# A new timetable for one stage of a hybrid decoder layer: sample step, recurrence, attention, W_out and norms in other slots beside the first FFN

## What was changed

The numbers of stage 0 in the table are others, and each task of it may now have slots of its own for every stage (STAGE_AT), so stages can be drawn together or apart. Stages -1, 1, 2 and 3 keep their numbers (their rows are only written out in another way). No instruction is added or removed; dependencies, banks, buffers and DMAs are made by the same rules.

```
-          0: {"rg": (4, 18), "rstat": 33, "att": (10, 15, 20, 26, 34, 37, 40, 46), "tail": (36, 37, 45, 54),
-              "wout": (42, 44, 51, 59), "n2": (53, 55, 57, 61), "n1": (35, 41, 46, 52), "xres": (23, 24, 25, 38)},
-SMP_SLOT = (*range(2, 27), 30, 31, 32, 36, 37)
-N2S_SLOT = 38
+          0: {"rg": (0, 18), "rstat": 33, "att": (10, 16, 19, 25, 35, 37, 44, 47), "tail": (36, 42, 44, 55),
+              "wout": (42, 47, 51, 62), "n2": (55, 55, 56, 63), "n1": (35, 40, 46, 57),
+              "xres": (26, 30, 23, 38)},
+N2S_SLOT = 40
+SMP_SLOT = (0, 1, 2, 3, 6, 7, 8, 9, 10, 11, 12, 13, 14, 15, 15, 16, 17, 18, 20, 20, 21, 22, 23, 24, 26, 28, 32, 33, 37, 37)
+STAGE_AT = {(0, "att", 1, 0): (0, 1, 3, 4, 5, 5, 7),
...
+            (0, "att", 1, 6): (0, 1, 2, 3, 4, 6, 6),
...
+            (0, "norm", "n1", 2, 1): (1, 2, 3, 7, 9),
...
+            (0, "rg", 1, 2): (0, 1, 2, 3, 4, 5, 6, 7, 8, 9, 10, 12, 12, 14, 15),
...
-        plan.append((start, ATT_AT if name == "att" and args[0] == 3 else range(stages), name, args))
+        at = ATT_AT if name == "att" and args[0] == 3 else range(stages)
+        plan.append((start, STAGE_AT.get((t, name) + args, at), name, args))
...
-        side = [(name, at.index(j - start), *args) for start, at, name, args in plan if j - start in at]
+        side = [(name, k, *args) for start, at, name, args in plan for k, slot in enumerate(at) if j - start == slot]
```

More of the change, by code:

```diff
@@ L129 @@
           "wout": (39, 41, 51, 60), "n2": (53, 55, 57, 62), "n1": (29, 38, 48, 56), "xres": (12, 13, 14, 15)}
-STARTS = {-1: {"kv": 10, "q": 10, "rg": (8, 20), "rstat": 34, "att": (13, 15, 18, 19, 24, 26, 30, 32), "tail": (35, 36, 37, 38),
-               "wout": (40, 41, 42, 43), "n2": (42, 44, 45, 46), "n1": (26, 31, 36, 40), "kv+": 45, "q+": 46},
-          0: {"rg": (4, 18), "rstat": 33, "att": (10, 15, 20, 26, 34, 37, 40, 46), "tail": (36, 37, 45, 54),
[3 rows of a table removed]
-          2: STEADY}
-SMP_SLOT = (*range(2, 27), 30, 31, 32, 36, 37)
@@ L138 @@
-N2S_SLOT = 38
+STARTS = {-1: {"kv": 10, "q": 10, "rg": (8, 20), "rstat": 34, "att": (13, 15, 18, 19, 24, 26, 30, 32),
+               "tail": (35, 36, 37, 38), "wout": (40, 41, 42, 43), "n2": (42, 44, 45, 46),
+               "n1": (26, 31, 36, 40), "kv+": 45, "q+": 46},
+          0: {"rg": (0, 18), "rstat": 33, "att": (10, 16, 19, 25, 35, 37, 44, 47), "tail": (36, 42, 44, 55),
+               "wout": (42, 47, 51, 62), "n2": (55, 55, 56, 63), "n1": (35, 40, 46, 57),
+               "xres": (26, 30, 23, 38)},
+          1: {"kv": 0, "q": 1, "rg": (3, 18), "rstat": 33, "att": (8, 13, 20, 28, 35, 38, 42, 47),
+               "tail": (36, 38, 46, 55), "wout": (44, 46, 54, 61), "n2": (53, 55, 57, 63),
+               "n1": (28, 38, 50, 56), "xres": (12, 13, 14, 15)},
+          2: {"kv": 0, "q": 1, "rg": (4, 16), "rstat": 31, "att": (10, 17, 20, 27, 32, 37, 42, 46),
+               "tail": (34, 35, 45, 54), "wout": (39, 41, 51, 60), "n2": (53, 55, 57, 62),
+               "n1": (29, 38, 48, 56), "xres": (12, 13, 14, 15)}}
@@ L139 @@
+N2S_SLOT = 40
 XSTG_SLOT = 10
 ATT_AT = (0, 1, 2, 3, 4, 7, 8)
+SMP_SLOT = (0, 1, 2, 3, 6, 7, 8, 9, 10, 11, 12, 13, 14, 15, 15, 16, 17, 18, 20, 20, 21, 22, 23, 24, 26, 28, 32, 33, 37, 37)
+STAGE_AT = {(0, "att", 1, 0): (0, 1, 3, 4, 5, 5, 7),
+            (0, "att", 1, 1): (0, 2, 2, 3, 6, 7, 8),
+            (0, "att", 1, 2): (1, 1, 2, 3, 4, 5, 7),
+            (0, "att", 1, 3): (0, 0, 1, 2, 5, 6, 8),
+            (0, "att", 1, 4): (0, 1, 2, 3, 4, 4, 6),
+            (0, "att", 1, 5): (0, 1, 2, 3, 3, 4, 7),
+            (0, "att", 1, 6): (0, 1, 2, 3, 4, 6, 6),
+            (0, "att", 1, 7): (0, 1, 2, 5, 5, 6, 6),
[11 rows of a table added]
+            (0, "rstat", 1): (1, 3, 4),
+            (0, "tail", 1, 1): (0, 1, 2, 3, 3),
+            (0, "tail", 1, 2): (0, 1, 4, 5, 7),
+            (0, "tail", 1, 3): (0, 1, 2, 3, 5),
+            (0, "wout", 1, 0): (0, 1),
+            (0, "wout", 1, 1): (2, 2),
+            (0, "wout", 1, 2): (0, 3),
+            (0, "wout", 1, 3): (0, 1)}
@@ L208, in timetable @@
     plan.sort(key=lambda p: p[0])
+    assert all(start + at[-1] < NSLOT[t] for start, at, name, args in plan), t
     for j in range(NSLOT[t]):
-        side = [(name, at.index(j - start), *args) for start, at, name, args in plan if j - start in at]
+        side = [(name, k, *args) for start, at, name, args in plan for k, slot in enumerate(at) if j - start == slot]
         ffn = [("ffn", j, t)] if 0 <= t < NT else []
```

## The computation

```
xn = rmsnorm(x, g1);  z = xn @ w_in            # x-branch | gelu gate | q | k | v
xc = conv4(xr);  r, i = sigmoid(block_diag(xc))  # recurrence (RG-LRU)
a = exp(-8 r softplus(-lambda));  h_t = a_t h_{t-1} + sqrt(1-a^2) (i xc)
rec = h * gelu(gate)
att = softmax([q k / 8, sink]) v               # self + 128 previous tokens, 8 heads, 2 kv heads
h = x + concat(rmsnorm(rec), rmsnorm(att)) @ w_out
y = h + (silu(hn @ w_gate) * (hn @ w_up)) @ w_down,   hn = rmsnorm(h, g2)
out = rmsnorm(y, g_final)
```

## The kernel as it stood

| | |
|---|---|
| time, median of 3 runs | 817.17 us (816.28 to 919.62) |
| time of the profiled execution | 815.69 us |
| its span, slowest core (0) | 814.2 us; the other cores 805.4 to 814.0 |
| stage 0 on core 0 (first FFN matmul of tile 0 to that of tile 1) | 132.8 to 331.9 us |
| TensorE / VectorE / ScalarE / GpSimd busy, whole span | 90 / 56 / 44 / 24 % |

### Profiler output for the unedited kernel

One profiled execution on the slowest core, in us unless ns is written; L12 is line 12 of the kernel. 1 busy time (PEld: TensorE's weight loads), 2 busy tenths in 40 slices (PEclk: granted clock), 3 DMA queues, 4 the chain that ended last, 5 costly groups with the idle time before them and its releaser, 6 DMA issues.

```text
span 814.2 us, 14790 instructions; the slowest of 8 cores (805.4 to 814.2 us)
## 1 busy us (share of the span) xinstructions
PE 729.2 (90%) x4567; PEld 363.9 (45%) x4650; DVE 455.4 (56%) x915; ACT 357.9 (44%) x654; POOL 194.3 (24%) x376
## 2 busy tenths in 40 slices
PE   1876499988989899999899999999879999999994
PEld 1432345544534445545455555544334444444441
DVE  3687852749348454385556555465746654633333
ACT  5386654493547253356465253357633332210102
POOL 3061621233144342124143122022021011100001
PEclk9995689999799999999999999999999999999998
DMA  8996132785778797489777586467765557745532
GB/s 241 314 229 159 53 113 32 131 173 80 190 131 176 145 204 145 119 203 260 168 165 177 118 220 149 124 192 231 139 162 157 132 126 184 257 137 163 154 117 103
DMA packets 74012, 131.76 MB, mean 162 GB/s; under 512 B 20320, under 2 KB 23552, under 8 KB 73776
## 3 DMA queue, kind: packets, MB, share of 16 engines
q1 hardware_dynamic: 59104, 104.99, 43.8%
q0 software_dynamic: 14832, 25.83, 21.8%
HBM read 127.48 MB, written 28.12 MB: 191 GB/s over the span
## 4 chain that ended last, share of the span: by engine, by line
PE 71%; issue 7%; DMA 6%; ACT 6%; DVE 5%; POOL 3%; SPq 1%; DVEq 0%; POOLq 0%; ACTq 0%
PE FB L603 30%; PE FB L632 15%; PE MB L461 7%; PE MB L572 5%; DMA wf_scr<-WF 3%; PE FB L461 2%; DMA RES<-w_in 2%; DMA PTS<-P 2%; PE FB L621 1%; ACT P L837 1%; DVE XC L1012 1%; PE MB L583 1%; PE MB L453 1%; PE FB L572 1%; ACT L826 1%
## 5 line engine op out<-in xcount | busy, mean ns | idle before, releaser
L603 PE MATMUL FB<-XT,WF 128*128 128x512 bf16 x1371 | 317.5, 380 | 2.4 <-issue 0.5
L603 PEld LDWEIGHTS FB<-XT,WF 128*128 128x128 bf16 x1408 | 134.6, 98 | 159.7 <-issue 7.1
L632 PE MATMUL FB<-WF,FFT 128*128 128x512 bf16 x642 | 152.6, 386 | 2.4 <-issue 1.1
L869 ACT ACTIVATE TH<-FB 128x512 f32<-128x512 f32 x88 | 52.6, 597 | 172.1 <-PE FB L603 169.8
L1098 DVE SCALAR_TENSOR_TENSOR TH<-TH,FB 128x512 f32<-128x512 f32 x88 | 60.3, 685 | 114.1 <-PE FB L603 111.0
L1312 POOL DMA_DIRECT2D WF<-w_ffn x102 | 58.2, 575 | 197.5 <-PE MB L583 52.9
L632 PEld LDWEIGHTS FB<-WF,FFT 128*128 128x128 bf16 x660 | 62.9, 99 | 75.3 <-issue 10.2
L1107 DVE TENSOR_TENSOR RES<-FB,RES 128x512 f32<-128x512 f32 x64 | 42.2, 690 | 63.1 <-PE FB L632 58.4
L461 PE MATMUL MB<-XT,WIN 128*128 128x512 bf16 x315 | 76.6, 385 | 0.7
L1237 POOL TENSOR_SCALAR SM<-SM 128x1 f32<-128x1 f32 (+1 forms) x68 | 17.4, 256 | 230.2 <-ACT JUNK L762 214.9
L1100 DVE SCALAR_TENSOR_TENSOR FFT<-FB,TH 128x512 bf16<-128x512 f32 x88 | 60.9, 692 | 9.4
(11 more groups left out here) (250 smaller groups left out, 869.8 us busy)
## 6 DMA issues: line engine op xcount, KB each, us to landing
WF<-wf_scr SPq DMA_DIRECT2D x162, 256.0 KB, 3.1
WF<-w_ffn POOLq DMA_DIRECT2D x94, 256.0 KB, 6.1
wf_scr<-WF SPq DMA_DIRECT2D x64, 256.0 KB, 6.8
RES<-xp SPq DMA_DIRECT2D x16, 512.0 KB, 8.3
y_p<-RES SPq DMA_DIRECT2D x16, 512.0 KB, 4.9
RES<-w_in SPq DMA_DIRECT2D x14, 512.0 KB, 7.3
XSTG<-xp SPq DMA_DIRECT2D x9, 512.0 KB, 8.0
RES<-w_out SPq DMA_DIRECT2D x8, 512.0 KB, 5.8
```

The costliest lines, as they stand in the source:

```text
L603: ins = e.matmul(FB[ib][:, :], w, XT2[:, c, :], start=(c == 0), stop=(c == 7))
L632: ins = e.matmul(FB[s][:, :], FFT[:, fl * 512 + s * 128:fl * 512 + (s + 1) * 128], w, start=(fl == 0), stop=(fl == HF - 1))
L869: e.activation(TH[:, f % 2, :], FB[2 * fl % 4][:, :], AF.Tanh, scale=0.5).then_inc(*done("th", t, f))
```

## On the chip

Faster: a run takes 1.0% less time than it did.

The changed kernel takes 808.52 us (median of 6 runs, 805.15 to 812.12) against 817.72 (6 runs from 815.51); the ratio of its runs to those of before is 0.990, with a 95% interval of 0.9874 to 0.9925. That is a gain of 8 us, 6 to 10, within the two per cent called no change, and 2.5 us above the forecast of 806.0. The profiled execution took 811.10 us, its slowest core is core 1 and not core 0. In some executions, whatever the kernel, the cores of a die (four of the eight) show a lower granted clock and take longer, as in the one of 919.62 us of before: the ratios leave these out, the medians don't, and `e8_first_xstg` and `e9_pd19`, which had one execution each without it, are read by that one.

A forecast was written before the change was run, and what follows sets the result against it. TensorE, busy 90% of the span, bounds the kernel; only stage 0's idle time and lower clock can be won. 15.0 - 4.4 = 10.6 us off 815.69 gives 805.1, plus 1.5 for the median: 806 us, range 799 to 815.

The forecast's parts named there:

- Part 1: Stage 0, slots 0 to 17: earlier recurrence puts gelu and square roots ahead of attention 0's P; gain 1.8 us.
- rival C: Slots 0 to 17: table loads crowd attention 0's P, TensorE waits 6.1 us in slot 14; gain 3.0, 814 us; chance 0.07.
- Part 2: Stage 0, slots 18 to 33: waits at attention 1, sample and attention 3 mostly go; 0.8 us stays at the sample's PV.
- The term of 15.0: Gain in us over stage 0's slots 0 to 33: 16.5 were lost, 1.5 stay.
- Part 3: Stage 0, slots 34 to 67: GpSimd's loads wait for stores on SyncE's queue and delay TensorE; net -4.4 us.
- the 9.9 us that were to be lost: Slots 34 to 67: 1.0 + 1.5 + 5.9 + 1.5 us lost, against 5.5 before.
- the full 5.9: Slot 49: TensorE's wait in us at W_out 1 for a bank, behind stores, load, sum, sink exp, PTS and XT.
- the bullet on the tail: Slots 34 to 67: the scaled tail's 3.0 us wait goes, as its power is now ahead of the load.
- B: No wait at W_out 1: second stores and XSTG land within 7 us; gain 18.0, 799 us; chance 0.15.
- D: DMA becomes the bound: stores landing 8 us later per block make it 5 us slower, 822; chance 0.08.
- E: Time given back at stage 0's tight end into stage 1, or on VectorE; gain 0 to 6, 811 to 817; chance 0.13.
- What was to be seen: Stage 0 at 188 to 189 us, idle 9 to 12, clock 0.98 to 0.99; longest TensorE wait at W_out 1.

The follow-up runs named there:

- e8_first_xstg: Kernel before with the new slots 0 to 33 of stage 0 and stage 1's XSTG load in slot 31, not 35; 802.67 us in its profiled run.
- e9_pd19: Changed kernel with attention 6's P and sum in slot 45, stage 1's XSTG in 31, sample's product in 19, not 20; 801.85 us, again 801.62 (0.9833).
- e3_p3early: Kernel before with only attention 3's scores, maximum and P moved ahead of gelu, square roots and their table loads; 809.99 us, ratio 0.994.
- e4_sum6: Changed kernel with attention 6's P and GpSimd's sink sum in slot 45, not 46, ahead of a weight load; 804.25 us, ratio 0.989.
- e5_xstg_late: Changed kernel with stage 1's XSTG load (block 1 of tile 3) in slot 37, not 35; 808.56 us, ratio 0.990.

## Looking back

### Why the prediction was right, and where it missed

**Sum.** Forecast 10.6 us and 806.0; measured 8 by the ratio (9.2 between the medians), and 808.5. By its own terms the sum is 815.69 - 10.6 + 1.5 = 806.6, so the figure was rounded the wrong way. The size of the gain was right to 2 or 3 us, but partly by luck: the term won was too large by 4.7 us on the mean core and the term lost by 2.5, and the two errors cancel in part.

**Part 1 (gelu and square roots ahead of P 0).** Right. The wait of 1.81 us at PV 0 is gone, the transposes of attention 0 have none, and rival C with its 6.1 us did not come. Forecast was P 0.3 us ahead of TensorE (10.8 and 11.1), measured 0.15 (173.96 and 174.11).

**Part 2 (slots 18 to 33).** The single step on attention 3 held (forecast 3.45 + 1.5, measured 4.6 in `e3_p3early`). The sample's PV waits 0.95 us as against 0.8, behind the instructions named. The term of 15.0 was mis-sized twice. What stays is 4.1 us on core 1, not 1.5: idle 99.91 - 97.81 = 2.1, with 0.95 at attention 1's transposes, and 0.02 x 99.9 = 2.0 of clock, where I had priced none behind short waits though the earlier trace rows showed a fall behind such waits. The 0.95 us are the smaller of the two waits at L542 in the earlier trace rows, 1.12 us on core 0 before, which the prediction let go: attention 1's P still waits for its maximum on VectorE. On core 5, where the clock is low for longer (0.95 over its slots 0 to 33), over 7 us stay. And the loss before was taken from core 0, the slowest in this stretch: 112.3 us against 110.7 in the mean. Core 0 did gain 13.1 us up to slot 34 (244.8 to 231.7), the mean core 10.3.

**Part 3 (slots 34 to 67).** The chain from the stores to ScalarE's copies was right, and `e4_sum6` shows it by taking one link out. The size, -4.4, was too large: -1.9 in the mean, -0.4 on core 0. Of the 9.9 us that were to be lost, core 1 lost 4.1 (idle 87.05 - 84.69 = 2.4, clock 0.02 x 87.05 = 1.7). Counted from its first stores at 240.56 us, as in the prediction, slot 42 comes at 9.3 (forecast 9.7), and the first block ended at 8.9 and not 12.4, so slots 43 and 44 had no wait on most cores. The second stores went out at 15.0 and not 18.6, and GpSimd was free 10.4 later and not 12.9, so XT was over at 30.0 and not 36.0. The error is the price of a block, taken from core 0 alone. On the eight cores of before the first block took 9.8 to 13.2 us from store to load and the second 9.3 to 12.9, core 0's being the longest of the second; in the changed kernel they took 7.7 to 10.8 and, on the seven cores that wait, 8.2 to 11.6. `e5_xstg_late` shows on core 2 that nearly the full 5.9 comes when the stores land late. The wait also stands one step sooner than forecast, at tail 2's transpose in slot 49, with only its rest at W_out 1, as PTS comes ahead of XT in the same order of ScalarE. So of the bullet on the tail half is right: its wait for the scaling is gone, but the same transpose now waits for PTS. And that wait was worth less than the 3.0 us put into the loss before: it stood on three cores alone.

**The rivals.** B (no wait) holds on cores 2 and 4, and nearly on 6 (0.47 us at W_out 1), though the stores didn't land within its 7 us; it fails on the other five. D (DMA bound) did not come. E had the right kind and the wrong place: the end of stage 0 is tight and shows no wait, but on core 1 the gain went in stage 1, 108 us behind the end of stage 0, in a load on SyncE's list that the change did not touch. I had looked only at what the change moves, not at what a faster stage would arrive at too early. It was there to be read before: 2.66 us at the same transpose on core 1 and 3.93 on core 4. E's other half, a wait of part 2 that comes back on VectorE, is the 0.95 us at attention 1.

**What was to be seen.** Stage 0 took 186.96 us on core 1 and about 187.1 on core 0, better than the 188 to 189 named, at clock 0.98, with 4.5 us idle and not 9 to 12. On core 1 the first part kept under 6 us of its loss. On five of eight cores the longest wait of the stage is in slot 49 (1.3 to 3.0 us, with GpSimd idle for a store ahead of it), but named ScalarE PTS, at the transpose ahead of W_out 1.

Five table loads stand between slot 9 and the end of attention 0's P in the changed kernel, each of 1.28 us, and TensorE doesn't wait for that P. Both kernels and `e3_p3early` show the next activation 0.01 to 0.02 us behind a load, and the load itself 0.02 us behind the activation ahead of it (GX is over at 175.43, the load starts at 175.45). By the page of the Trainium skill that was weighed ("ScalarE: Activation LUTs", section "What ACT_TABLE_LOAD costs"), which adds a drain of about 1380 ns to each load, the wait would have been the 6.6 us that the prediction estimated; the traces don't agree with it.

### What to carry to other kernels

Before pricing the removal of stalls on a kernel of many cores, measure each stall on all cores: one that stands on every core with the same length (3.45 us here) is worth its full price, one that depends on a landing is worth its mean, and it widens the distance of the slowest core from the mean. When a stage gets shorter, list the loads that a queue issues behind waits for landings, also in the next stage, and move those with slack ahead of such waits; here that took one number and gave 3.6 us between the medians beside the faster stage (ratios to before of 0.987 and 0.990, whose intervals overlap), and at most 2.7 without it. Then look one stage further: here a wait for the next item on that list took part of it back. A short operation whose result others need should not stand behind a load that waits for a store on the same engine.
